# Reordered ranked passes and another numbering of slots in a sparse expert stage

### What does this kernel compute?

```python
def _hier_moe(h, rg_w, rg_b, re_w, re_b, w_gate, w_up, w_down):
    pg = softmax(h @ rg_w + rg_b)                 # 4 groups
    g_val, g_idx = top_k(pg, 1)                   # one group for each token
    le = logits of the 8 experts of that group
    e_val, e_idx = top_k(softmax(le), 2)          # two experts inside it
    w = g_val * e_val / sum(e_val)
    for o in range(4):                            # 8 experts in each, hidden width 256
        hid = silu(h @ w_gate[o]) * (h @ w_up[o])
        out = out + (hid * c_o) @ w_down[o]       # c_o is w where chosen, else 0
    ...
return rmsnorm(x + out)
```

### Which lines change?

A new constant `slot` takes the place of `row` where a choice's slot number is compared: partition c now holds slot 16*(c mod 8) + 2*((c mod 64) div 8) + c div 64, so consecutive slots lie 64 and 8 partitions apart. Partitions 0 to 63 hold the even slots, 64 to 127 the odd ones, so in a pair the first expert now takes even slot numbers and the second odd ones (`adj` and two more small vector operations). The order of the 18 ranked passes changes from PSPSPPSPSPPSPSSSSS to PPPPPSPSSPSSSPSSSS.

```diff
+        "slot": np.broadcast_to(16 * (q % 8) + 2 * (q % 64 // 8) + q // 64, (P, P)),
...
-            chain.note(V.tensor_tensor(row_hot[:, :, at], bc(ch["pos"][:, :, at], P, 3), bc(bc(m["row"], t1 - t0, 1), 2, 1),
+            chain.note(V.tensor_tensor(row_hot[:, :, at], bc(ch["pos"][:, :, at], P, 3), bc(bc(m["slot"], t1 - t0, 1), 2, 1),
                                        ALU.is_equal))
...
-    order = statics + [(singles if kind == "S" else pairs).pop(0) for kind in "PSPSPPSPSPPSPSSSSS"]
+    order = statics + [(singles if kind == "S" else pairs).pop(0) for kind in "PPPPPSPSSPSSSPSSSS"]
...
-                    V.tensor_tensor(row_hot[:, n:n + 4], bc(c[name][:, n:n + 4], P, 2), bc(m["row"], 4, 1), ALU.is_equal
+                    V.tensor_tensor(row_hot[:, n:n + 4], bc(c[name][:, n:n + 4], P, 2), bc(m["slot"], 4, 1), ALU.is_equal
                                     ).then_inc(hot_ready, 1)
...
-                ts(by_half(adj)[:, 0], paired[:, 0], -P / 2, ALU.mult)
+                for h in range(2):
+                    ts(by_half(adj)[:, h], paired[:, h], float(h - P), ALU.mult)
...
-                tt(c["adj"], c["adj"], c["main"], ALU.mult)
-                tt(c["row"], c["row"], c["adj"], ALU.add)
+                ts(c["t"], c["adj"], -0.5, ALU.is_lt)
+                tt(c["t"], c["t"], c["q"], ALU.mult)
+                tt(c["t"], c["t"], c["adj"], ALU.add)
+                tt(c["t"], c["t"], c["main"], ALU.mult)
+                tt(c["row"], c["row"], c["t"], ALU.add)
```

### Where does the old version spend its time?

The page is one execution under the profiler, slowest core; times in us unless marked ns, Lnnn a source line. Parts: engine busy times, 40 slices in busy tenths (PEclk is TensorE's granted clock), DMA queues, the critical chain, the costliest instruction groups (busy, mean ns, idle before and its releaser), DMA issues. The chain is left out here.

```text
span 1111.4 us, 13469 instructions
## 1 busy us (share of the span) xinstructions
PE 1002.5 (90%) x5091; PEld 585.9 (53%) x5091; DVE 498.2 (45%) x1221; ACT 279.2 (25%) x630; POOL 163.7 (15%) x152
## 2 busy tenths in 40 slices
PE   6999999974799989999999999996999988888963
PEld 4434777764555456767667455564454433333421
DVE  3477660059725456766665224274632111111135
ACT  3200011030122377656565011020001100000161
POOL 4000000025301131200110000011211211111222
PEclk9999999986899999999999999996999989899987
DMA  9201020032400091000000242546899999999864
GB/s 253 98 6 39 1 76 1 1 40 79 85 12 1 1 236 75 2 1 2 1 1 1 76 145 102 208 175 235 299 294 356 372 393 397 395 375 396 302 240 163
DMA packets 53922, 164.89 MB, mean 148 GB/s; under 512 B 24634, under 2 KB 26746, under 8 KB 41496
## 3 DMA queue, kind: packets, MB, share of 16 engines
q1 hardware_dynamic: 45184, 144.42, 35.9%
q0 software_dynamic: 8672, 19.61, 6.6%
HBM read 146.36 MB, written 26.29 MB: 155 GB/s over the span
## 5 line engine op out<-in xcount | busy, mean ns | idle before, releaser
L1935 PE MATMUL banks<-shared,wout 128*64 128x512 f32 (+1 forms) x416 | 153.3, 640 | 17.3 <-issue 15.0
L1543 PE MATMUL banks<-wout,shared 128*128 128x512 f32 x256 | 112.7, 594 | 0.5 <-PEq L1206 0.5
L368 PE MATMUL banks<-x,wout 128*128 128x512 f32 x256 | 112.0, 594 | 1.1 <-DVE x L409 1.1
L1935 PEld LDWEIGHTS banks<-shared,wout 128*64 128x64 f32 (+1 forms) x416 | 57.9, 174 | 88.5 <-issue 88.2
L1254 ACT ACTIVATE shared<-shared,low 128x640 f32<-128x640 f32 (+7 forms) x128 | 92.9, 729 | 2.6 <-DVE low L1341 2.1
L1983 DVE SCALAR_TENSOR_TENSOR mix_bt<-mix_bt,slot_coef,banks 128x256 f32<-128x256 f32 x24 | 11.5, 481 | 173.6 <-ACT mix_bt L1963 173.6
L1304 PE MATMUL banks<-consts,shared 128*128 128x128 f32 x528 | 77.8, 282 | 4.4 <-ACT shared L1254 3.6
L368 PEld LDWEIGHTS banks<-x,wout 128*128 128x128 f32 x256 | 47.8, 190 | 60.2 <-issue 58.1
L1304 PEld LDWEIGHTS banks<-consts,shared 128*128 128x128 f32 x528 | 56.0, 140 | 43.8 <-issue 38.2
L1543 PEld LDWEIGHTS banks<-wout,shared 128*128 128x128 f32 x256 | 47.6, 190 | 55.2 <-issue 55.2
L1957 PE MATMUL banks<-shared,hidt 128*64 128x512 f32 (+1 forms) x208 | 72.5, 596 | 1.2 <-DVE wout L2000 1.2
(11 more groups left out here) (358 smaller groups left out, 1287.7 us busy)
## 6 DMA issues: line engine op xcount, KB each, us to landing
shared<-in_exp_w_down SPq DMA_DIRECT2D x26, 1024.0 KB, 18.2
shared<-in_exp_w_gate SPq DMA_DIRECT2D x26, 1024.0 KB, 14.0
shared<-in_exp_w_up SPq DMA_DIRECT2D x26, 1024.0 KB, 24.5
x<-in_exp_w_gate SPq DMA_DIRECT2D x6, 1024.0 KB, 14.5
x<-in_exp_w_up SPq DMA_DIRECT2D x6, 1024.0 KB, 22.1
x<-in_exp_w_down SPq DMA_DIRECT2D x6, 1024.0 KB, 21.5
shared<-in_x SPq DMA_DIRECT2D x8, 512.0 KB, 7.9
wout<-in_w_in SPq DMA_DIRECT2D x2, 2048.0 KB, 8.6
```

Of the source, the lines that this page charges most:

```text
L368: ins = nc.tensor.matmul(bank[:], slot[:, c, c0:c0 + P], ht[:, c, half * 512:half * 512 + 512], **flags)
L1543: ins = nc.tensor.matmul(psum[n % 4], src[:, i * P:i * P + P], m["wout"][:, k, half * 512:half * 512 + 512], start=k == 0, stop=k == KD - 1)
L1935: ins = nc.tensor.matmul(psum[2 + p][rows].rearrange("p (a f) -> p a f", a=2), xt[:, p, k, rows], wgu[b][:, :, k], start=k == 0, stop=k == ...
```

### How fast was the old version?

| | |
|---|---|
| time, median of 3 runs (lowest to highest) | 1113.54 us (1113.49 to 1115.85) |
| the profiled execution: its time / its span | 1113.31 us / 1111.4 us |
| mean granted TensorE clock | 0.952 |
| PE busy | 1002.5 us (90%) |
| DVE, ACT, POOL busy | 498.2, 279.2, 163.7 us |
| weights and other plain transfers (queue 1) | 144.42 MB, 35.9% of 16 engines |
| indirect transfers (queue 0) | 19.61 MB, 6.6% of 16 engines |
| L1935, gate and up products, 18 ranked passes: busy | 153.3 us |

### What happened to the run time?

New time over old: 1.0052, so slower.

The changed kernel takes 1119.05 us (median of 8 runs, 1115.83 to 1120.58) against 1113.51 us before (8 runs). The ratio is 1.0052, with a 95% interval of 1.0041 to 1.0063: slower, by 5.5 us. The profiled execution took 1118.53 us, its span is 1116.6 us.

The account below looks back on a forecast made before the run. The prediction took the weight loads to set the pace in the ranked passes. It summed 1113.5 us less 1.5 for the order and 2 for the numbering to 1110 us, range 1099 to 1117.

Parts of the forecast that it names:

- 2 us of gain: Weight loads, add into x_rows and reload: the new slot numbering might even the engines' load; 2 us counted, sign shown by no row.
- The prediction's ground: Ranked passes from about 858 us: DMA busy 0.99 to 1.03, PE waits ahead of most pairs, 9.7 us loading per expert.
- 2 us saved: End of ranked passes: a last pair replaces two singles, so pass 21 begins at about 1029 us instead of 1030.8.
- The start: Pass 20, the last pair: begins at about 1017 us, when the 28th expert's weights land, whatever the order.
- the allowance for the slowed product: After the last wait: a slowed product can take back 1 to 2 us of the 2 us saved.
- 1.5 us were forecast: Order of passes: the net gain entered in the sum, 1.5 us off 1113.5 us.
- The rival: Weight loads: rows bunched in pairs too, 3% slower, 6.4 us over 22 loads, about 1118 us; slower by over 0.2%: 0.22.

### Why was the prediction wrong?

**The main cause.** The new slot numbering, with the old order of passes kept, took 1117.5 us, a ratio of 1.0044 (1.0027 to 1.0060) to the kernel before. The new order alone took 1113.7 us, 1.0010 (0.9997 to 1.0023). Together they are at 1.0052. So the loss that is clear of noise is the numbering, and it is a matter of where the filled rows lie: three other numberings, with the same vector operations and the same bytes (144.48 and 19.61 MB), gave 1103.3, 1102.2 and 1117.7 us, all with the old order.

**What the numbering does.** The prediction said that it changes which DMA engines carry the filled rows, and took 2 us of gain for it although no row showed the sign. This is the step that failed. The sign was the other one: the numbering alone cost 0.44%, about 5 us. A look at the numbering could have given a reason to doubt it: slots 0 to 63 fill the partitions whose number modulo 8 is below 4. The runs fit a rule in which partitions 0 to 3 and 32 to 35 go to one DMA engine, 4 to 7 and 36 to 39 to the next, and so on. Five numberings are compared. In the two called four apart, an expert's consecutive slots lie four partitions apart (in a single also in alternating halves); the next slots then fill the neighbouring partitions first, or, in the one called late neighbours, the partitions 32 apart first. In the bunched one they fill four neighbouring partitions and the four that lie 32 above before any others. The tokens of each expert (27 to 110) are taken from the reference's router, and filled rows are added up by that rule over the 24 passes:

| numbering | rows on the busiest engine | mean of the eight busiest | time, old order of passes | ratio to the kernel before |
|---|---|---|---|---|
| four apart, late neighbours | 145 | 135 | 1102.2 us | 0.9907 |
| four apart | 145 | 135 | 1103.3 us | 0.9913 |
| as before (consecutive) | 184 | 165 | 1111.3 to 1113.5 us | 1 |
| of the change (eight apart) | 191 | 190 | 1117.5 us | 1.0044 |
| bunched | 192 | 190 | 1117.7 us | 1.0052 |

The mean over all 16 engines is 128. The counts are worked out, the times measured; the first and the last row were timed beside runs of the kernel before at 1111.3 us, the second and the fourth beside runs at 1113.3 us, so rows are compared by their ratios. Two other rules fall: contiguous groups of eight partitions would give the changed numbering 145 rows on the busiest engine and the old one 192, and it was slower; dealing modulo 16 would give the late-neighbour numbering 192 and the old one 144, and it was 9 us faster. More widely, an engine number can be made of any four of the seven bits of the partition number, in 35 ways. Of these only two put the five numberings in the measured order in both columns: the rule above, and one that takes bit 0 in place of bit 3, which would give the late-neighbour numbering 172 rows on the busiest engine and its sister 152, although their ratios, 0.9907 and 0.9913, are the same within noise. The Trainium skill, "DMA: Bandwidth & Descriptors", section "The descriptor swizzle", gives for a transfer of 1 MiB to 128 partitions engine = 8 * (partition >> 6) + ((partition >> 2) & 7); the five numberings measured here agree with that for indirect transfers in which many rows are left out.

Why old and new differ although their busiest engines do not by much (184 and 191): in singles both fill half of the engines first. In pairs, by the same rule, the old numbering gives each of eight engines four rows with the first 32 slots of an expert, the new one gives four engines eight rows each and four none. No run changed pairs alone, so that the pairs make the difference is worked out and not shown. Nor do the times rise in proportion to either column.

**How it reaches the end.** The prediction's ground was right: the weight loads set the pace here, and PE waits ahead of pairs. If a weight load is spread over all engines and lands with its slowest, rows bunched on some of them slow every load; the profile does not show engines singly, so this link is argued and not shown. What it does show is that the loads are slower. Between two pairs that PE had to wait for, eight loads apart (those with the 19th and the 27th expert, old order), one expert took, from the starts of their products in one profiled execution each:

| numbering | from, to | per expert |
|---|---|---|
| four apart, late neighbours | 925.09, 999.37 us | 9.29 us |
| four apart | 925.58, 1000.28 us | 9.34 us |
| as before | 930.51, 1007.21 us | 9.59 us |
| of the change | 928.82, 1007.40 us | 9.82 us |
| bunched | 928.43, 1007.77 us | 9.92 us |

The chains of waits of the late-neighbour numbering (first) and of the bunched one show the start of the starved stretch and its end:

```profile
838.20 7.02 PE banks L1936 x32
...
920.92 4.16 issue
925.09 9.51 PE banks L1936 x32
...
998.83 0.54 issue
999.37 7.09 PE banks L1936 x32
...
1035.67 9.40 DMA x_rows<-wout,tok
...
1046.47 12.62 DMA shared<-x_rows
```

```profile
836.48 7.02 PE banks L1936 x32
...
925.38 3.05 issue
928.43 8.67 PE banks L1936 x32
...
1004.05 3.71 issue
1007.77 9.96 PE banks L1936 x32
...
1046.93 10.13 DMA x_rows<-wout,tok
...
1058.46 14.36 DMA shared<-x_rows
```

Of the 10.8 us by which the late-neighbour span is shorter than that of before, 5.1 lie between the product of pass 7 and that of the 19th expert (92.0 us before, 86.9), 2.4 in the eight loads behind, and 0.6 and 1.6 in the add and the reload of `x_rows` (10.00 and 14.26 us before). In the changed kernel the same terms go the other way: 4.7 us until pass 21, 0.2 and 1.5 in the add and the reload. The 1.5 us of the reload are not explained: with the new numbering alone the reload took 14.24 us, with the bunched one 14.36 and with the new order alone 14.46, all close to the 14.26 of before, and only the two parts together showed 15.80.

**The order of passes.** The prediction said that it removes no byte, that the last pair would start at about 1017 us, and that 2 us saved would lose 1 to 2 of it to a slowed product. With the order alone the pair started at 1016.8; its product took 10.04 us instead of 7.02, so 3.0 us were lost and pass 21 began at 1031.6 instead of 1030.8. The start held; the allowance for the slowed product was too small. That product ran for its first six of ten microseconds at a granted clock of 0.50, the lower level (1.2 instead of 2.4 GHz), after PE had waited 3.72 us. The net of the order alone is not to be told from zero (1.0010, 0.9997 to 1.0023), where 1.5 us were forecast.

**The rival.** The prediction's way to the other side, filled rows bunched on half of the DMA engines in pairs too and loads slower by 3%, has the right sign and nearly the time: 1119.05 us against its 1118. Between the two pairs the loads slowed by 2.4% (9.82 against 9.59 us). That the two times lie so close is in part luck, as 1.7 us of the loss are in the add and the reload behind the loads, which it left out. The diff says which partitions the first 64 slots fill. Two candidate rules for the dealing of rows, by four with a partner 32 above or modulo 16, make the new numbering the worse one; a third, by contiguous groups of eight, makes it the better one. That was reason to give this rival more weight, and not enough to settle the sign without a run.

### What carries over to other kernels?

Where indirect transfers with rows left out run beside loads that keep the DMA engines busy, the placing of the filled rows can count: filling slots so that consecutive ones lie four partitions apart, alternating between the halves, was worth 9 to 10 us here without moving a byte. Before numbering slots, write down which partitions the first half of them fills and add up the rows by engine. A change of order that kept the bytes and the passes gave nothing that could be measured here, where the loads set the pace (1.0010 with the old numbering; 1103.8 against 1103.3 us with the slots four apart).

### What did the runs show of the hardware?

- Which partitions hold the filled rows of gathers and scatters changes the time, and the five numberings fit a load by groups of four partitions with those 32 above. The worst and the best numbering differ by 1.5% of the whole kernel (ratios 1.0052 and 0.9907), although the indirect queue takes only 6.6% of 16 engines over the span. Whether the engine itself or something else that serves the same eight partitions is the limit was not separated.
- A high mean DMA share does not tell an even load from an uneven one: the changed kernel reads 1.00 over 842 to 1034 us at 374 GB/s, the one before 1.01 at 387. The share drops only late, to 0.97 and 0.92. This would fit less loaded engines that have run out of work, but also loads not yet issued.
- After PE waited 3.72 us its next gate and up product took 10.04 us, and after 0.54 us it took 7.09, but after 3.84 us (four apart, old order) it also took 7.09. The granted clock was 0.70 in the mean over the product of 10.04 us (0.50 in its first six microseconds) and 1.00 over the two of 7.09 us. So a wait costs a slow product when the clock falls, and its length alone does not tell whether it will: what decides stays open.
